# The first stage of a hybrid attention / gated-delta block: order of loads, where the shift is added, and how the modulation products are laid out

**Profiler page.** One profiled execution on the slowest core, in us unless ns is written; L12 is line 12 of the kernel. 1 busy time (PEld: TensorE's weight loads), 2 busy tenths in 40 slices (PEclk: granted clock), 3 DMA queues, 4 the chain that ended last, 5 costly groups with the idle time before them and its releaser, 6 DMA issues.

```text
span 770.8 us, 9680 instructions; the slowest of 8 cores (744.2 to 770.8 us)
## 1 busy us (share of the span) xinstructions
PE 651.9 (85%) x3618; PEld 530.3 (69%) x3618; DVE 454.8 (59%) x723; ACT 313.0 (41%) x510; POOL 130.5 (17%) x116
## 2 busy tenths in 40 slices
PE   4392999979999998998796886999989766799896
PEld 1131999868888883465464576998978626799885
DVE  0449944687866631335689711677533556788874
ACT  0544732614144425433543531231211034777653
POOL 0032000111111110132299210022211002000000
PEclk9785999978888887899987998999999889799999
DMA  8984063064546323142300056411234377599981
GB/s 258 326 305 151 1 219 110 1 192 150 191 151 218 110 80 110 55 149 70 72 1 0 11 134 219 110 55 55 83 142 161 134 258 263 182 333 347 335 304 53
DMA packets 50496, 117.52 MB, mean 152 GB/s; under 512 B 16816, under 2 KB 35428, under 8 KB 39188
## 3 DMA queue, kind: packets, MB, share of 16 engines
q1 hardware_dynamic: 49876, 113.77, 45.1%
q0 software_dynamic: 288, 2.62, 1.0%
q10 hardware_dynamic: 288, 0.52, 0.2%
HBM read 108.99 MB, written 7.42 MB: 151 GB/s over the span
## 4 chain that ended last, share of the span: by engine, by line
PE 64%; DVE 12%; DMA 11%; ACT 6%; issue 5%; SPq 1%; DVEq 0%; ACTq 0%
PE ps L1879 14%; PE ps L1786 12%; DMA slots<-wring 9%; PE ps L1802 6%; PE ps L1857 5%; PE ps L2087 4%; PE ps L1818 4%; PE ps L1793 2%; PE ps L1934 2%; PE ps L2055 2%; DVE xu L1332 2%; PE ps L1953 2%; PE ps L1782 2%; PE ps L1967 1%; PE ps L1941 1%
## 5 line engine op out<-in xcount | busy, mean ns | idle before, releaser
L1726 DVE TENSOR_TENSOR wlo<-slots,whi 128x2048 fp32r<-128x2048 f32 x36 | 82.4, 2292 | 27.1 <-ACT whi L1259 26.7
L1259 ACT ACTIVATE whi<-slots 128x2048 fp32r<-128x2048 f32 x37 | 70.7, 1917 | 28.1 <-DMA slots<-wring 19.3
L1818 PE MATMUL ps<-whi,mT 128*128 128x256 f32 x416 | 78.0, 289 | 4.6 <-DVE mT L1732 1.5
L1879 PE MATMUL ps<-x_hi,wvk 128*128 128x434 f32 x192 | 75.0, 390 | 0.0
L1879 PE MATMUL ps<-x_hi,slot_lo 128*128 128x434 f32 x192 | 73.7, 384 | 0.0
L1879 PE MATMUL ps<-x_lo,wvk 128*128 128x434 f32 x192 | 73.6, 384 | 0.0
L1818 PEld LDWEIGHTS ps<-whi,mT 128*128 128x128 f32 x416 | 66.0, 196 | 5.5 <-issue 3.0
L911 POOL TENSOR_TENSOR t<-craw,cBk 128x1280 f32<-128x1280 f32 x8 | 29.1, 3638 | 190.8 <-DVE craw L1429 190.8
L1818 PE MATMUL ps<-wlo,mT 128*128 128x256 f32 x208 | 59.5, 286 | 0.0
L1833 PE MATMUL ps<-slots,scb 128*2 128x256 f32 x128 | 31.7, 412 | 24.7 <-DMA slots<-wring 24.7
L1553 DVE SCALAR_TENSOR_TENSOR QK<-slots,scb,QK 128x256 f32<-128x256 f32 x112 | 45.0, 481 | 0.0
(11 more groups left out here) (270 smaller groups left out, 1371.1 us busy)
## 6 DMA issues: line engine op xcount, KB each, us to landing
slots<-wring SPq DMA_DIRECT2D x85, 1024.0 KB, 7.8
xu<-xg SPq DMA_DIRECT2D x8, 651.0 KB, 23.2
d_U<-Ub SPq DMA_DIRECT2D x13, 256.0 KB, 2.3
Ul<-d_U SPq DMA_DIRECT2D x13, 256.0 KB, 3.4
vld<-d_vt SPq DMA_DIRECT2D x13, 256.0 KB, 3.5
m<-d_mod POOLq DMA_DIRECT2D x1, 2048.0 KB, 9.9
wck_raw<-wck SPq DMA_DIRECT2D x1, 1216.0 KB, 26.5
d_vt<-levels SPq DMA_DIRECT2D x4, 256.0 KB, 7.1
```

The lines of the kernel that those rows point to most:

```text
L1259: act.activation(whi[n % NHI][:], w, ACT.Copy).then_inc(s_hi, 1)
L1726: dve.tensor_tensor(wlo[n % NLO][:], slot(SPLITS[n]), whi[n % NHI][:].bitcast(F32), ALU.subtract).then_inc(s_lo, 1)
L1818: mm = pe.matmul(ps[:, b, c * CW:(c + 1) * CW], stationary[:, x, k], w[y][:, k], start=(k == 0 and m == 0), stop=(k == KD - 1 and m == 2))
L1879: mm = pe.matmul(ps[:, b, 0:XCH], w[y][:, k], (x_hi, x_lo)[x][:, k, XCH * c:XCH * (c + 1)], start=(k == 0 and n == 0), stop=(k == KD - 1 a ...
```

**Timings so far.**

| | before |
|---|---|
| median of 3 runs | 778.72 us (774.43 to 782.49) |
| span of the profiled execution, slowest core (core 5) | 770.8 us |
| spans of the 8 cores | 744.2 to 770.8 us |
| busy: PE, PEld, DVE, ACT, POOL | 651.9, 530.3, 454.8, 313.0, 130.5 us |
| TensorE busy from 60 to 70 us | 0.43 us |
| HBM read, mean rate | 108.99 MB, 151 GB/s |

**Computes.**

```python
def rmsnorm(x, g):
    xf = x.astype(jnp.float32)
    y = xf * lax.rsqrt(jnp.mean(xf * xf, axis=-1, keepdims=True) + EPS)
    return (y * g.astype(jnp.float32)).astype(x.dtype)

def modulate(h, shift, scale):
    return h * (1.0 + scale) + shift
...
        mod = jax.nn.silu(c) @ w_mod[layer] + b_mod[layer]
        mod_c = jax.nn.silu(c_ctx) @ w_mod[layer] + b_mod[layer]
        sh1, sc1, gt1, sh2, sc2, gt2 = jnp.split(mod[:, None, :], 6, axis=-1)
        sh1c, sc1c, gt1c, sh2c, sc2c, gt2c = jnp.split(mod_c, 6)
        u = modulate(rmsnorm(x, g_pre_mix[layer]), sh1, sc1)
        uc = modulate(rmsnorm(h_c, g_pre_mix[layer]), sh1c, sc1c)
...
    cq, ckv, kr, qkv_raw, z, beta_raw, alpha_raw, gate_a, gate_b = split_cols(u @ w_in)
    cq_c, ckv_c, kr_c, qkv_c, z_c, beta_c, alpha_c, gate_a_c, gate_b_c = split_cols(uc @ w_in)
```

**Change tried.**

- The inputs and the latent weights are loaded first, then the chunks of w_mod, those of the scale ahead of those of the shift.
- The mod1 products use four column groups of TensorE: the operand silu(c) is padded to 32 columns, product k goes to partitions 32(k mod 4), and a product with a 0/1 matrix (sel4) adds the four groups while it turns the result to columns.
- VectorE normalises all eight parts; GpSimd none.
- x_hi and x_lo hold the scaled input only. Two columns in front of the inputs (X0 = 2) hold the two shift vectors, so each key/value product yields weights times shift in its first two columns, which ScalarE adds as a bias at eviction. For the latents a product of the shift columns ("shift"), spread over the partitions ("base"), is added at eviction ("lat") on VectorE.
- In PLAN, mod1 of the shift stands among the latent tiles, the two partial sums behind latent tiles 7 and 9.

```diff
+X0 = XW - NTILE * TW
...
-XPOOL = 3
+CW = 256
+SC = D // CW
+GRP = 32
...
-    names = [("mod", j) for j in range(8 + 2 * EARLY)]
+    names = [("mod", j) for j in (*range(SC, 2 * SC), *range(SC), *range(8, 8 + 2 * EARLY))]
...
-    for c in range(2 * D // CW):
-        add(("mod1", c), (0, 1, 2, 3, 7))
-        if c == 4:
-            for i in range(3):
-                add(("xss", i), (4, 5, 6))
-        if c == 6:
-            add(("wck",))
-    add(("modT",), (7,))
-    add(("u",))
-    for t in range(NTILE):
-        add(("ckv", t), A)
-        if t < EARLY:
-            add(("part", t))
+    for i in range(3):
+        add(("xss", i), (0, 1, 2))
+    add(("xn",))
+    add(("wck",))
+    for c in range(SC, 2 * SC):
+        add(("mod1", c), C)
+    add(("modT", 1), C)
+    for n in range(len(CUTS)):
+        add(("cut", n))
+
+    W6 = (0, 1, 2, 3, 4, 5)
+    for t in range(2):
+        add(("ckv", t), W6)
+    for c in range(SC):
+        add(("mod1", c), C)
+        if c % 2:
+            add(("ckv", 2 + c // 2), W6)
+    add(("modT", 0), C)
+    add(("pads",))
+    add(("ckv", 4), W6)
+    add(("shift",), C)
+    add(("ckv", 5), W6)
+    for a in range(2):
+        add(("base", a), C)
+    for t in range(5):
+        add(("lat", t))
+    for t in range(6, NTILE):
+        add(("ckv", t), W6)
+        add(("lat", t - 1))
         if t == 7:
-            add(("mod2", 0), C)
+            add(("part", 0))
+    add(("lat", NTILE - 1))
+    add(("part", 1))
+    add(("mod2", 0), C)
     add(("ckvn",))
...
+        latbase = t2[:, CQ:CQ + 2 * CKW].rearrange("p (a n) -> p a n", a=2)
+        mrow = kflat[:, q0:q0 + 2 * D].rearrange("p (a n) -> p a n", a=2)
+        srow = kflat[0:2, q0 + D:q0 + D + 2 * CKW].rearrange("p (a n) -> p a n", a=2)
...
+            for k in range(KD):
+                sp.dma_start(xu[:, k], xg[:, k]).then_inc(s_xk[k], 16)
+            sp.dma_start(wck_raw[:], wck.rearrange("p (k n) -> p k n", k=KD)).then_inc(s_wck, 16)
             for n in range(NSLOT):
                 load(n)
-            for k in range(KD):
-                sp.dma_start(xu[:, k], xg[:, k]).then_inc(s_xk[k], 16)
...
-                if key == ("mod1", 7 - NSLOT):
-
-                    sp.dma_start(wck_raw[:], wck.rearrange("p (k n) -> p k n", k=KD)).then_inc(s_wck, 16)
+                if key == ("mod1", 2 * SC - 1):
...
-                elif kind == "modT":
-                    pool.wait_ge(s_rst, 1)
-                    for k in range(KD - XPOOL, KD):
-                        ins = pool.tensor_tensor(xu[:, k], xu[:, k], rst, ALU.mult)
-                    ins.then_inc(s_xp, 1)
...
-                    act.activation(mrow[:, CW * key[1]:CW * (key[1] + 1)], ps[0:2, b, 0:CW], ACT.Copy).then_inc(s_read[b], 1)
+                    a, c = divmod(key[1], SC)
+                    act.activation(mrow[:, a, CW * c:CW * (c + 1)], ps[:, b, 0:CW], ACT.Copy).then_inc(s_read[b], 1)
...
-                elif kind == "u":
+                elif kind == "cut":
+                    n = key[1]
+                    a, cut = CUTS[n]
+                    act.wait_ge(s_xs, KD)
                     act.wait_ge(s_scale1, 1)
-                    normalised(act)
-                    for n, (a, cut) in enumerate(CUTS):
-                        for k in range(0, KD, 2):
-                            ins = act.activation(xu[:, k, cut], xu[:, k, cut], ACT.Identity, bias=modc[:, k, a:a + 1], scale=scale1[:, k, a:a + 1])
-                        ins.then_inc(s_ua, 1)
-                        modulated(act, n)
-                        for k in range(KD):
-                            act.activation(x_hi[:, k, cut], xu[:, k, cut], ACT.Copy).then_inc(s_xhi, 1)
-                elif kind == "ckv":
+                    for k in range(KD):
+                        act.activation(x_hi[:, k, cut], xu[:, k, cut], ACT.Copy, scale=scale1[:, k, a:a + 1]).then_inc(s_xhi, 1)
+                elif kind == "pads":
+                    act.wait_ge(s_shift, 1)
+                    act.activation(x_hi[:, :, 0:2], modc[:, 0:KD], ACT.Copy).then_inc(s_pad, 1)
+                elif kind == "shift":
+
+                    b = filled(act, key)
+                    for a in range(2):
+                        ins = act.activation(srow[:, a], ps[0:2, b, 0:CKW], ACT.Copy, scale=ident[0:2, a:a + 1])
+                    ins.then_inc(s_read[b], 1)
+                elif kind == "base":
+                    b = filled(act, key)
+                    act.activation(latbase[:, key[1]], ps[:, b, 0:CKW], ACT.Copy).then_inc(s_read[b], 1)
+                elif kind == "lat":
                     t = key[1]
-                    b = filled(act, key)
-                    act.activation(ctok[:, t], ps[:, b, 0:CKW], ACT.Copy)
-                    if t:
-                        drained(act, ("ckv", t - 1))
-                    act.activation(cjunk[:, 0:CKV], ps[:, b, 0:CKV], ACT.Square, accum_out=stat[:, t:t + 1]).then_inc(s_read[b], 1)
+                    drained(act, ("ckv", t))
+                    own.wait()
+                    own.mark(act.activation(cjunk[:, 0:CKV], ctok[:, t, 0:CKV], ACT.Square, accum_out=stat[:, t:t + 1]))
                 elif kind == "ckvn":
-                    drained(act, ("ckv", NTILE - 1))
-                    drained(act, ("ckv", NTILE - 2))
+                    own.wait()
                     rsqrt(stat[:, 16:16 + NTILE], stat[:, 0:NTILE], 1.0 / CKV).then_inc(s_krstd, 1)
...
+                    of = kvb[:, m % 2]
+                    if c == 0:
+                        own.mark(act.activation(of, ps[:, b, 0:2], ACT.Copy))
+                        own.wait()
+                        cut = CUTS[0][1]
+                        act.activation(craw[:, cut], ps[:, b, cut], ACT.Identity, bias=of[:, 1:2])
+                        act.activation(craw[:, cut.stop:XCH], ps[:, b, cut.stop:XCH], ACT.Identity, bias=of[:, 0:1]).then_inc(s_read[b], 1)
+                    else:
+                        act.activation(craw[:, XCH * c:XCH * (c + 1)], ps[:, b, 0:XCH], ACT.Identity, bias=of[:, 0:1]).then_inc(s_read[b], 1)
...
+                elif kind == "xn":
+                    dve.wait_ge(s_const, 16)
+                    dve.tensor_reduce(sel4[:], ident.rearrange("p (g a) -> p a g", g=P // GRP)[:, 0:2], AX.X, ALU.add).then_inc(s_sel4, 1)
                     dve.wait_ge(s_rst, 1)
-                    for k in range(KD - XPOOL):
+                    for k in range(KD):
                         dve.tensor_tensor(xu[:, k], xu[:, k], rst, ALU.mult).then_inc(s_xs, 1)
+                elif kind == "wck":
                     dve.wait_ge(s_wckh, 1)
                     dve.tensor_tensor(wck_lo[:], wck_raw[:], wck_hi[:].bitcast(F32), ALU.subtract).then_inc(s_wckl, 1)
+                elif kind == "modT":
+                    a = key[1]
+                    half = slice(a * KD, (a + 1) * KD)
                     b = filled(dve, key)
                     dve.wait_ge(s_small, 16)
-                    dve.tensor_tensor(modc[:], ps[:, b, 0:4 * KD].rearrange("p (m a) -> p m a", a=2),
-                                      vec[:, C_BMOD:C_BMOD + 2 * KD].unsqueeze(2).broadcast_to([P, 2 * KD, 2]), ALU.add).then_inc(s_read[b], 1)
+                    ins = dve.tensor_tensor(modc[:, half], ps[:, b, 0:2 * KD].rearrange("p (m a) -> p m a", a=2),
+                                            vec[:, C_BMOD + a * KD:C_BMOD + (a + 1) * KD].unsqueeze(2).broadcast_to([P, KD, 2]), ALU.add)
+                    ins.then_inc(s_read[b], 1)
                     drained(dve, key)
-                    dve.scalar_tensor_tensor(out=scale1[:], in0=modc[:, KD:], scalar=1.0,
-                                             in1=vec[:, C_G1:C_G1 + KD].unsqueeze(2).broadcast_to([P, KD, 2]),
-                                             op0=ALU.add, op1=ALU.mult).then_inc(s_scale1, 1)
-                elif kind == "u":
+                    if a:
+                        dve.scalar_tensor_tensor(out=scale1[:], in0=modc[:, half], scalar=1.0,
+                                                 in1=vec[:, C_G1:C_G1 + KD].unsqueeze(2).broadcast_to([P, KD, 2]),
+                                                 op0=ALU.add, op1=ALU.mult).then_inc(s_scale1, 1)
+                    else:
+                        dve.memset(stat[:, 61:62], 0.0).then_inc(s_shift, 1)
+                elif kind == "cut":
+                    n = key[1]
+                    a, cut = CUTS[n]
+                    dve.wait_ge(s_xs, KD)
                     dve.wait_ge(s_scale1, 1)
-                    normalised(dve)
-
-                    def modulate(n):
-                        a, cut = CUTS[n]
-                        for k in range(1, KD, 2):
-                            ins = dve.tensor_scalar(xu[:, k, cut], xu[:, k, cut], scale1[:, k, a:a + 1], modc[:, k, a:a + 1], ALU.mult, ALU.add)
-                        ins.then_inc(s_ud, 1)
-                        if n == len(CUTS) - 1:
-                            dve.wait_ge(s_ud, n + 1)
-
```

(91 more changed lines are left out.)

1 line of the change is left out of this document (removed).

**Outcome.** Slower: a run takes 1.4% more time than it did.

| | before | after |
|---|---|---|
| median of 5 runs | 779.32 us (774.43 to 782.49) | 790.12 us (783.09 to 794.52) |
| ratio | | 1.0137, 95% interval 1.0081 to 1.0192 |
| span of the profiled execution, slowest core | 770.8 us (core 5) | 787.2 us (core 6) |
| median span of cores 4 to 7 | 768.8 us | 781.8 us |
| first latent product, slowest core | 74.71 us | 52.56 us |

The kernel became slower, by 10.8 us in the medians. The front is 22 us shorter, and the stage behind it starts later than before. The ratio is taken from undisturbed executions alone (neither die over 1% behind the other at a lower granted clock), and spans are compared on cores 4 to 7, since in the profiled execution of before the cores 0 to 3 had a median granted clock of 0.929, against 0.894 on cores 4 to 7 and 0.888 and 0.878 on the two dies of after.

What follows compares the result with a forecast made beforehand. A serial front before TensorE's first latent product was taken as the bound. The first key/value product 3 to 4 us earlier, less half a microsecond or more for a cold restart, gave minus 3 us: 776 us, range 764 to 785.

Steps and rivals of the forecast that it cites:

- most of the front's gain does not arrive: First latent product starts some 25 us earlier, but the first key/value product only 3 to 4 us earlier than 119.64.
- the way to the first key/value product: Latents end near 95 us, partial sum 1 at 102 to 103, then q weights load, q products end near 116.
- The first latent product: TensorE's start on the latents: inputs at about 22 us, normalisation from 30 to 42, wck_lo until 45, first cut until 49.
- The latents: Ten latent tiles and one shift tile of 3.4 us on TensorE, with mod chunks and half-clock starts, end near 95 us.
- Partial sum 1: On VectorE after the last latent tile: takes 6.2 us, done at 102 to 103 us; before at 101.55.
- The first load of q's weights: Load into the slots that partial sum 1 frees: 5 us for the first, 8 for both.
- The q products with a product of partial sum 1 between them: TensorE products after q's weights load: 5.37, then 1 and 2 us, ending near 116 us.
- TensorE's restart after its wait for q: TensorE restarts cold after waiting for q's weights: half a microsecond or more taken off the gain.
- what follows the first key/value product is unchanged: Latent transposes, tables, gates and convolution hang on the first key/value product and stay unchanged.
- the larger evictions: Evictions on ScalarE grow by about 1 us a head, off the path.
- the column tiles: Four mod chunks on TensorE take 1 us each if the column tiles overlap, 3.4 if not.
- The strongest way to the other side: Column tiles do not overlap, weights load late, latents end at 103, q lands at 119: 784 us; slower had chance 0.15.

**Why the prediction was wrong.**

**The main cause.** The change made the kernel 1.4% slower (779.32 to 790.12 us), though its new front by itself (inputs first, column tiles, the shift added behind the products) makes it faster, because it brought two side effects with it. First, it put the partial sums of w_mod, which free the weight slots of q, behind latent evictions on VectorE that wait for TensorE: partial sum 1 was done at 107.8 us instead of 101.6, q's weights landed 7 us after that, and the first key/value product moved from 119.2 to 123.8 us although the latents ended 10 us earlier. Second, it took the latents out of the round of PSUM banks 0 to 3, so that much later a decay product fell on a bank whose scores ScalarE had not read yet; the stretch of the scores went from 88.0 to 93.6 us. With both undone and the new front kept, the kernel took 0.985 of the time before (0.977 to 0.993). With the partial sums alone moved ahead it took 1.000 (0.996 to 1.005), with the old banks alone 1.003 (0.998 to 1.009), with neither 1.014.

The sizes are clearest on the cores whose mean granted clock was 0.88 to 0.91, taking the slowest of them in each execution and the median of that: 772.5 us before, 781.5 after, 762.0 with both undone, 775.5 with the old banks alone and 765.4 with the partial sums alone moved ahead. So the new front by itself is worth 10.5 us, the late partial sums cost 13.5 to 16 us (13.1 in the kernel before, with its old front), and the moved banks 3.4 to 6 us (3.5 in the kernel before).

**Right: most of the front's gain does not arrive.** The prediction said that the first latent product comes 25 us earlier (it came 22 earlier, 52.56 against 74.71 us) and that only 3 to 4 us of it reach the key/value products, since q's weights can't load before partial sum 1, the second of two sums on VectorE that read the weight slots, is done. The mechanism is shown from both sides. With both partial sums moved into VectorE's idle time the key/value products started at 109.7 us. In the kernel before, with its old front and the partial sums held back, they started at 132.8 us instead of 119.2, and the time was 1.021 of before. With partial sum 0 alone moved ahead they started at 124.1 us, so partial sum 1 is the one that counts.

**Wrong in size, and so in sign: the way to the first key/value product.** The prediction's sum gave 116 us, the slowest core had 126.3. Every term on that path was too small:

- The first latent product came at 52.6 us, not 49. VectorE began to normalise at 34.0 us and not at 30: the last input was squared at 25.7 us, and the products that add up the squares (six entries in the profile), TensorE's first work after 27.4 us without any, took 4.57 us, where they took 2.46 before.
- The latents took 48.6 us from first to last, not 46. A tile was priced at 3.4 us, while the row that it was read from, 28.75 us for eight, gives 3.6.
- Partial sum 1 was done at 107.8 us, not at 102 to 103: the two terms above, and 6.6 us for the sum itself.
- The first load of q's weights took 7.1 us, not 5.
- The q products with a product of partial sum 1 between them took 11.1 us, not 8.4.

The last is the clearest. The prediction took off half a microsecond or more for TensorE's restart after its wait for q, and the restart cost 2.8 us: the first q products took 8.15 us, not 5.37. TensorE had waited 13.0 us, and the granted clock was 0.50 (1.2 GHz) from 115.2 to 120 us, where before it was 1.00 (2.4 GHz) over the same products. The Trainium skill, "TensorE: Matmul & The Clock Gate", section "What's actually happening", says that "the default state is throttled, and activity releases the throttle"; the trace agrees, with 8.15 us behind a wait and 5.57 us at a granted clock of 1.00 for the same products in the run where they followed the latents without one. So a gain of 3 us was a loss of 4.6 us in the median of the cores and 6.6 on the slowest.

The two lines of before on the products that add up the squares and on three chunks of w_mod (TensorE, core 5):

```profile
45.85 2.46 PE L1840 MATMUL ps<-early,tri 128*128 128x434 f32 x6
48.24 10.52 PE L1833 MATMUL ps<-slots,scb 128*2 128x256 f32 x48
```

**Missed: the banks.** The prediction said that what follows the first key/value product is unchanged. Its code is, but its banks are not. The change gave the ten latent tiles another group of banks, so that every later user of banks 0 to 3 moved by two. Decay product 9 moved from bank 3 to bank 1, waited 2.63 us for the softmax's read of the scores, and then ran at half the clock (2.04 us for what took 1.02). Shifting the round of banks in the kernel before, with nothing else changed, made the same wait and the same stretch of scores (93.4 us). Giving the changed kernel its old banks took the stretch back to 87.9 us and the time to 1.003. The trace locates 4 to 6 us of this, and so do the cores at a granted clock of 0.88 to 0.91 (3.4 to 6 us). The ratios of the three comparisons say more, 1.0, 1.5 and 1.8% (8 to 14 us): they go by the slowest core, which with the moved banks was often one with a granted clock below 0.88. That the banks bring that about is not shown.

**Right: the larger evictions cost nothing.** The prediction put the larger evictions of the key/value products off the path. With both side effects undone these products start 9.2 us earlier than before and the kernel gains 10.5 us by the same measure, so the new evictions and the added shift products cost nothing that shows.

**Right: the column tiles.** The prediction priced a chunk of w_mod at 1 us if the tiles overlap. Two chunks took 1.86 us, 0.93 each, where three took 10.52 us before, 3.5 each, both at a granted clock of 1.00. That is 3.8 times as fast. The Trainium skill, "TensorE: Matmul & The Clock Gate", section "Part 3: Packing small matmuls — row/col tiling", says that multiplications at different tile positions run "concurrently in the same array"; the trace agrees.

**The strongest way to the other side** was put at 784 us: the column tiles don't overlap, and q's weights land at 119 us. The tiles did overlap, the weights landed at 115, and the kernel took 790 us all the same: the path that the prediction named was the right one, and its margin of 3 us was smaller than the errors of its terms.

**What to carry to other kernels.**

A stage that gets shorter gains only what the next buffer's release lets through: write down for each slot who frees it, and put work that frees a slot ahead of work that waits for another engine, in the order of the engine that does both. When fills are handed out from a shared round of banks, any change to the users of a round moves all later users, so compare the bank of every fill before and after, above all where a long-lived result is read slowly. Price a restart of TensorE after a wait at its low clock, not at the clock of the stage around it. And look at the granted clock of every core before reading a ratio of 1%: the slowest core may be one that ran a stretch at 0.8.

**What the runs showed of the hardware that was not expected.**

With one wait of 2.63 us of TensorE added, a stage of 88 us became 5 to 6 us longer. The products behind the wait ran at half the clock (2.04 us instead of 1.02, granted clock 0.50), and the clock was 0.76 instead of 1.00 over the ten microseconds from 364 us. Late key/value products alone, 13.6 us later and without that wait, left the same stage at 87.8 us.

One pair of cores can run at a granted clock of about 0.8 for the last 96 us of the kernel while the others do the same work at a higher clock: in the changed kernel 0.80 on core 6 against 0.96 on core 5, and 185.7 us against 177.5 from the first product of L2112 to the end. Since the metric is the slowest core, that is about 8 us in its profiled execution.
